# ConvFFN: seven of 22 channel chunks convolved on VectorE instead of TensorE

**Profile.** One profiled execution on the slowest core, in us unless ns is written; L12 is line 12 of the kernel. 1 busy time (PEld: TensorE's weight loads), 2 busy tenths in 40 slices (PEclk: granted clock), 3 DMA queues, 4 the chain that ended last, 5 costly groups with the idle time before them and its releaser, 6 DMA issues.

```text
span 2661.4 us, 37115 instructions; the slowest of 8 cores (2636.3 to 2661.4 us)
## 1 busy us (share of the span) xinstructions
PE 2309.7 (87%) x11524; PEld 1086.7 (41%) x11736; DVE 1330.8 (50%) x1785; ACT 1164.3 (44%) x1951; POOL 967.7 (36%) x1241
## 2 busy tenths in 40 slices
PE   2683589888899847999889999998998999999895
PEld 1441334333344313555434444443443444444342
DVE  2674757887888875777712222221442222222234
ACT  2565878887888861445422222221111222222111
POOL 1000022221222100222447766675225777766322
PEclk9896899999999978999989999999999999999998
DMA  9546299998765359899724343436863443433784
GB/s 180 143 135 187 59 182 151 156 146 143 127 123 115 83 103 298 258 269 281 224 70 109 93 109 97 112 96 211 275 218 102 110 111 94 108 92 93 227 276 131
DMA packets 285902, 405.62 MB, mean 152 GB/s; under 512 B 72048, under 2 KB 197872, under 8 KB 285456
## 3 DMA queue, kind: packets, MB, share of 16 engines
q1 hardware_dynamic: 188800, 277.28, 37.2%
q0 software_dynamic: 96912, 125.97, 24.4%
HBM read 285.23 MB, written 114.96 MB: 150 GB/s over the span
## 4 chain that ended last, share of the span: by engine, by line
PE 52%; SPq 3%; DMA 2%; issue 2%; DVE 1%; POOL 1%; ACT 1%; DVEq 0%; ACTq 0%; POOLq 0%
PE ps L1557 21%; PE ps L1598 11%; PE ps L1577 9%; PE ps L1263 4%; PE ps L1254 4%; SPq L1509 3%; PE ps L1247 2%; PE ps L1273 1%; DMA UT<-U 1%; DMA GG<-gate_s 1%; POOL PB L1740 1%; DMA RB<-r_s 0%; DMA PB<-P 0%; POOL out L1754 0%; DVE U L1667 0%
## 5 line engine op out<-in xcount | busy, mean ns | idle before, releaser
L1557 PE MATMUL ps<-H,rgn 128*128 128x512 bf16 (+1 forms) x3435 | 633.4, 343 | 25.4 <-DVE U L1667 17.3
L1557 PEld LDWEIGHTS ps<-H,rgn 128*128 128x128 bf16 x3520 | 302.6, 98 | 372.0 <-issue 36.8
L1728 POOL TENSOR_TENSOR DG<-I,FCQ 128x2048 bf16<-128x2048 bf16 x88 | 318.9, 3632 | 306.8 <-PE ps L1577 303.2
L1667 DVE CAST U<-ps 128x512 bf16<-128x512 f32 (+1 forms) x220 | 127.5, 597 | 502.0 <-PE ps L1557 302.0
L1624 ACT ACTIVATE U<-ps 128x512 bf16<-128x512 f32 (+1 forms) x220 | 110.6, 524 | 554.9 <-PE ps L1557 319.0
L1740 POOL DMA_DIRECT2D PB<-P x704 | 345.8, 500 | 14.1 <-DVE P L1710 8.4
L1577 PE MATMUL ps<-UT,DG 128*128 128x512 bf16 x1408 | 325.0, 388 | 13.3 <-DMA UT<-U 12.1
L1710 DVE SCALAR_TENSOR_TENSOR P<-ps,FBQ,GTG 128x512 bf16<-128x512 f32 x176 | 131.9, 750 | 221.6 <-PE ps L1577 212.2
L1577 PEld LDWEIGHTS ps<-UT,DG 128*128 128x128 bf16 x1408 | 134.1, 98 | 183.9 <-issue 21.3
L1654 ACT ACTIVATE GTG<-ps,FBQ 128x512 f32<-128x512 f32 x176 | 120.7, 687 | 189.4 <-DVE P L1710 140.1
L1355 POOL DMA_DIRECT2D x_s<-XQ x128 | 66.3, 530 | 334.2 <-DVE XQ L1338 332.5
(11 more groups left out here) (175 smaller groups left out, 3400.6 us busy)
## 6 DMA issues: line engine op xcount, KB each, us to landing
UT<-U SPq DMA_DIRECT2D x704, 70.1 KB, 2.1
gate_s<-GR SPq DMA_DIRECT2D x128, 256.0 KB, 8.2
GG<-gate_s SPq DMA_DIRECT2D x64, 512.0 KB, 5.8
rgn<-wu_s SPq DMA_DIRECT2D x44, 512.0 KB, 5.1
PB<-P POOLq DMA_DIRECT2D x704, 32.0 KB, 2.0
rgn<-wd_s SPq DMA_DIRECT2D x40, 512.0 KB, 6.0
wdh<-wd_s SPq DMA_DIRECT2D x40, 512.0 KB, 6.2
XA<-x SPq DMA_DIRECT2D x8, 2048.0 KB, 11.5
```

Source lines behind the costliest of these rows:

```text
L1557: ins = e.matmul(o, lhsT=w[:, kc, (c % 2) * 128:(c % 2) * 128 + 128], rhs=rhs, start=kc == 0, stop=kc == 7)
L1667: return e.tensor_copy(out=dst, in_=src)
L1728: e.tensor_tensor(out=DG[d % 3][:], in0=I32[:].unsqueeze(1).broadcast_to([128, 64, 32]), in1=FCQ[:, 2 * (s % 22) + wi, :].unsqueeze(2).bro ...
```

**Timings so far.**

- median time: 2656.01 us
- three runs: 2652.58, 2656.01, 2956.92 us
- span of the profiled execution, slowest core: 2661.4 us
- spans of the 8 cores: 2636.3 to 2661.4 us
- granted clock, mean by core: 0.958 to 0.965
- TensorE busy: 2309.7 us (87%)
- VectorE busy: 1330.8 us (50%)
- ScalarE busy: 1164.3 us (44%)
- GpSimd busy: 967.7 us (36%)
- chain that ended last, by engine: TensorE 52%, DMA queue of SyncE 3%, DMA 2%, VectorE 1%

**Task.**

```python
def dwconv2d(u, w, bias):
    c = u.shape[-1]
    y = lax.conv_general_dilated(u, w[:, :, None, :].astype(u.dtype), window_strides=(1, 1),
                                 padding="SAME", dimension_numbers=("NHWC", "HWIO", "NHWC"),
                                 feature_group_count=c)
    return y + bias
...
def conv_ffn(h, rows, w_up, conv_w, conv_b, w_down):
    b, n, _ = h.shape
    u = (h @ w_up).reshape(b, rows, n // rows, 2 * D_FF)
    u = dwconv2d(u, conv_w, conv_b).reshape(b, n, 2 * D_FF)
    gate, val = jnp.split(u, 2, axis=-1)
    return (jax.nn.gelu(gate) * val) @ w_down
```

**Patch.** In each half, chunks 0 to 6 (NDC = 7) are convolved on VectorE and chunks 7 to 21 (NPC = 15) as before. For the first kind ScalarE evicts `up` in raster order into DU (bf16, gate and value apart), VectorE makes nine shifted multiply-adds over 1024 tokens into an f32 accumulator, ScalarE applies gelu to the gate's accumulator in place, and VectorE writes the product straight to PB, with no turning DMAs. There are 14 pieces (chunk, half of its rows) in each half, and the order of work on every engine interleaves them with the 15 others: TensorE does `up`, `conv` of the chunk before, and the gate or value half of a VectorE chunk. All evictions of `up` are now on ScalarE. P has one buffer (a second for the last chunk). The copies that turn P are issued after each quarter. The scaling rows for the residual are loaded after the taps, in the space of the accumulators. The last down step goes tile by tile. The columns of w_up are reordered on the host, so that a panel holds gate and value of one chunk.

```diff
+NDC = 7
+NPC = 15
@@ TensorE
+        def up_half(half, i):
+            slot, full = panel_at["d", half, i // 2]
+            for n in range(5):
+                unit(d_unit(half, i, n), WUP[slot], full, slot, (i % 2,), n)
...
-            for c in range(22):
-                up(22 * half + c)
-                if c > 0:
-                    conv(22 * half + c - 1)
-            conv(22 * half + 21)
+            for i in range(2):
+                up_half(half, i)
+            for k in range(NPC):
+                up(half, k)
+                if k > 0:
+                    conv(half, k - 1)
+                if k + 2 < NHALF:
+                    up_half(half, k + 2)
+            conv(half, NPC - 1)
             for u in range(8):
-                down(half, u)
+                if half == 1 and u == 7:
+                    down_by_tile(half, u)
+                else:
+                    down(half, u)
@@ ScalarE
+            raster(half, 0)
+            if half == 1:
+                ends(0, 7)
+            raster(half, 1)
+            for k in range(NPC):
+                turned(half, k)
+                if k == 1 or k == NPC - 2:
+                    gate(half, k)
+                if k > 0:
+                    conv_gate(half, k - 1)
+                if k + 2 < NHALF:
+                    raster(half, k + 2)
+                if k == 0:
+                    gate(half, 0)
+                elif k + 1 < NPIECE - 1:
+                    gate(half, k + 1)
+            conv_gate(half, NPC - 1)
@@ VectorE
+        def tap(half, m, wi, n):
+            i, part = m // 2, m % 2
+            dr, dc = order[n]
+            src = DU[(2 * i + wi) % 3][:].rearrange("p (r c) -> p r c", c=64)
+            acc = (ACG[m % 2] if wi == 0 else ACV)[:].rearrange("p (r c) -> p r c", c=64)
+            w = TAP[:, i, wi, 3 * (dr + 1) + dc + 1:3 * (dr + 1) + dc + 2]
...
+            c0, c1 = max(0, -dc), 64 - max(0, dc)
+            r0 = 16 * part + half + dr
+            if n == 0:
...
+                ins = e.tensor_scalar(out=acc, in0=src[:, r0:r0 + 16, :], scalar1=w, scalar2=TAP[:, i, wi, 9:10], op0=ALU.mult, op1=ALU.add)
+            else:
+                q.wait_ge("t_tap", tap_base[half, m, wi, n - 1] + 1)
+                a = acc[:, lo:hi, c0:c1]
+                ins = e.scalar_tensor_tensor(out=a, in0=src[:, r0 + lo:r0 + hi, c0 + dc:c1 + dc], scalar=w, in1=a, op0=ALU.mult, op1=ALU.add)
...
+        def product(half, m):
...
+            for r in range(2):
+                e.tensor_tensor(out=o[:, r, :, 8 * part:8 * part + 8, :], in0=v[:, r], in1=g[:, r], op=ALU.mult).then_inc(*inc("t_out"))
...
+        def piece(half, m):
+            steps = []
+            for n in range(9):
+                if m + 1 < NPIECE:
+                    steps.append((m + 1, 0, n))
+                steps.append((m, 1, n))
+            before = len(steps) - 6 if m > 0 else len(steps)
+            for n, step in enumerate(steps):
+                if n >= before and n < before + 4:
+                    gated(half, m - 1, n - before)
+                tap(half, *step)
+            product(half, m)
...
+            for n in range(9):
+                tap(half, 0, 0, n)
+            for m in range(NPIECE):
+                piece(half, m)
+            for k in range(NPC - 2, NPC):
+                for g in range(4):
+                    gated(half, k, g)
```

More of the change, by code:

```diff
@@ L74, in build_program @@
     fbq_d = din("fbq", [128, 44, 4])
+    tap_d = din("taps", [128, NDC, 2, 10])
     i32_d = din("i32", [128, 32], BF16)
@@ L1233, in sp_b @@
         q.wait_ge("cv_wu", 256)
-        for i in range(4):
-            e.dma_start(out=RG[i][:].rearrange("p (kc c) -> p kc c", c=256), in_=wu_s[:, :, (i % 2 * 11 + i // 2) * 256:(i % 2 * 11 + i // 2 + 1) * 256]).then_inc(*inc(f"w{i}", 16))
+        for i, c in enumerate((NDC, NDC + 1, 0, 1)):
+            e.dma_start(out=RG[i][:].rearrange("p (kc c) -> p kc c", c=256), in_=wu_s[:, :, c * 256:(c + 1) * 256]).then_inc(*inc(f"w{i}", 16))
     def pe_b(q):
@@ L1403, in build_program @@
     UT = [al(f"UT{i}", [128, 2, 4, PL], BF16) for i in range(2)]
+    px_off = al.off + 4096
     P = [al(f"P{i}", [128, 4, 512], BF16) for i in range(2)]
     GTG = [al(f"GTG{i}", [128, 512], F32) for i in range(2)]
-    dn_end = al.off
+    DU = [Alloc(dn_off - 384 - 12288 + 4224 * ((i + 1) % 3))(f"DU{i}", [128, 33 * 64], BF16) for i in range(3)]
+    ACG = [Alloc(row_off)("ACG0", [128, 1024], F32), Alloc(px_off)("ACG1", [128, 1024], F32)]
+    ACV = Alloc(row_off + 4096)("ACV", [128, 1024], F32)
     al = Alloc(dn_off)
@@ L1426, in down_banks, with p_unit, d_unit, conv_no @@
         return [4 * (u % 2) + j for j in range(4)]
[L1428 to L1456, removed]
+    def p_unit(half, k, n):
+        return UNITS * half + 9 * k + 5 * (2 + min(k, NHALF - 2)) + n
+    def d_unit(half, e, n):
+        return UNITS * half + 9 * max(e - 1, 0) + 5 * e + n
+    def conv_no(half, k):
+        return NPC * half + k
+    def p_chunk(k):
+        return NDC + k
+    def p_buffer(k):
+        return 1 if k == NPC - 1 else 0
     panel_at, panel_after = {}, {}
@@ L1468, in build_program, with tap_count, up_panel @@
     for half_ in range(2):
-        for i_ in range(22):
-            place(("up", half_, i_ // 2, i_ % 2), i_ % 4, ("u_mm", u_use(22 * half_ + 2 * (i_ // 2) + 1, 8) + 1))
+        for k_ in range(NPC):
+            place(("p", half_, k_), k_ % 2, ("u_mm", p_unit(half_, k_, 8) + 1))
+        for i_ in range(NDC):
+            place(("d", half_, i_), 2 + i_ % 2, ("u_mm", d_unit(half_, 2 * i_ + 1, 4) + 1))
         for i_ in range(48):
             u_, g_ = i_ // 6, i_ % 6
-            place(("down", half_, u_, g_), (2, 3, 0, 1, 4, 5, 6, 7)[i_ % 8], ("d_mm", 22 * (8 * half_ + u_) + 4 * g_ + min(4, 22 - 4 * g_)))
+            place(("down", half_, u_, g_), (3, 2, 1, 0, 4, 5, 6, 7)[i_ % 8], ("d_mm", 22 * (8 * half_ + u_) + 4 * g_ + min(4, 22 - 4 * g_)))
+    def tap_count(half, m):
+        return 18 * NPIECE * half + (9 if m == 0 else 9 + 18 * m)
     def sp_g(q):
         e = q.e
-        def up_panel(half, cp, wi):
-            slot, _ = panel_at["up", half, cp, wi]
-            after = panel_after["up", half, cp, wi]
+        def up_panel(kind, half, i):
+            slot, _ = panel_at[kind, half, i]
+            after = panel_after[kind, half, i]
+            c = i if kind == "d" else p_chunk(i)
             if after:
                 q.wait_ge(*after)
-            if half == 0:
-                q.wait_ge("cv_wu", 256)
-            e.dma_start(out=WUP[slot], in_=wu_s[:, :, (wi * 11 + cp) * 256:(wi * 11 + cp + 1) * 256]).then_inc(*inc(f"w{slot}", 16))
+            e.dma_start(out=WUP[slot], in_=wu_s[:, :, c * 256:(c + 1) * 256]).then_inc(*inc(f"w{slot}", 16))
         def down_panel(half, u, g):
@@ L1493, in down_panel, with turn_u @@
             if slot >= 4:
-                q.wait_ge("v_mm", 176 * (half + 1))
-                q.wait_ge("v_p", 88 * (half + 1))
+                q.wait_ge("v_mm", 8 * NPC * (half + 1))
+                q.wait_ge("v_p", 4 * NPC * (half + 1))
             q.wait_ge("cv_wd", 352)
             e.dma_start(out=WDP[slot][:, 0:nc_, :], in_=wd_s[u % 2][:, 4 * g:4 * g + nc_, :]).then_inc(*inc(f"w{slot}", 16))
-        def turn_u(s):
-            for k in range(9):
-                u_done(q, u_use(s, k))
+        def turn_u(half, k):
+            s = conv_no(half, k)
+            q.wait_ge("u_act", p_unit(half, k, 8) + 1)
             q.wait_ge("v_mm", 8 * (s - 1))
@@ L1509, in turn_u, with residual_rows @@
                     e.dma_start(out=UT[s % 2][32 * p:32 * p + 32, :, g, :], in_=U[32 * g:32 * g + 32, :, p, :]).then_inc(*inc("u_dma", 16))
+        def residual_rows(half):
+            q.wait_ge("t_out", 2 * NPIECE * (half + 1))
+            e.dma_start(out=G2ROW[:], in_=row_s[1:2].broadcast_to([128, D])).then_inc(*inc("rows2", 16))
+            e.dma_start(out=FGROW[:], in_=fg_d.broadcast_to([128, D])).then_inc(*inc("rows2", 16))
         for half in range(2):
-            for wi in range(2):
-                if half == 1:
-                    up_panel(half, 0, wi)
-            for c in range(22):
[L1516 to L1521, removed]
+            if half == 1:
+                for i in range(2):
+                    up_panel("d", half, i)
+                    up_panel("p", half, i)
+            for k in range(NPC):
+                turn_u(half, k)
+                if k + 2 < NPC:
+                    up_panel("p", half, k + 2)
+                if k % 2 == 0 and k // 2 + 2 < NDC:
+                    up_panel("d", half, k // 2 + 2)
+            residual_rows(half)
             for g in range(4):
                 down_panel(half, 0, g)
-            q.wait_ge("u_mm", u_use(22 * half + 21, 8) + 1)
+            q.wait_ge("u_mm", UNITS * (half + 1))
             for u in range(8):
@@ L1533, in pe_g, with unit, up, conv @@
         e = q.e
[L1535 to L1561, removed]
+        def unit(use, panel, full, slot, wis, n):
```

(236 more changed lines are left out.)

105 lines of the change are left out of this document (43 added, 62 removed).

**Estimate beforehand.** The prediction took TensorE to bound the kernel where the change acts. From 2656 us it took 103 for removed matmuls, added 8 for late starts and took 3 at the end: 2558, rounded up to 2562 us, range 2538 to 2610.

**After the run.** The edit cost 1.2% of the run time.

The kernel with the change takes 2689.05 and 2692.99 us, against 2652.58 to 2659.25 us before: 1.012 times the time of before, 95% interval 1.0077 to 1.0162. It is slower by about 1.2%, where 2562 us was forecast. (In this and the other comparisons executions in which one die ran at a lower clock than the other are left out; they fall on kernels of both kinds.)

The account below looks back on a forecast made before the run.

Parts of the forecast that it names:

- TensorE bounds the stage: Where the change acts, TensorE was taken as the limit: busy 99.5 of 100 us, VectorE 27.
- 14 chunks without convolution matmuls remove 103 us: Convolution on TensorE: 7.39 us a chunk no longer spent on 14 chunks, so TensorE loses 103 us.
- A tap costs 1.25 us: VectorE's convolution: each of 18 taps of 1024 elements in a turn costs 1.25 us, 22.5 us together.
- The strongest way to the other side: VectorE's taps cost 1.8 us, a turn 37 us, the kernel about 2741 us; slower by over 2% had chance 0.06.
- VectorE's turn takes 27 us and fits below TensorE's 29: Loop turn: VectorE's taps, product and gated products take 27 us, hidden below TensorE's 29 with 2 us to spare.
- ScalarE has ample time for the evictions: Evictions in the loop turns: ScalarE has ample idle time to take them; no size in us was given.
- The clock holds at 1.00: Clock: expected to stay at 1.00, as it did with TensorE at 99% and VectorE at 78%.
- 5 to 10 us of TensorE idle at the late starts: Start of each half: VectorE starts late behind 9 first taps, idling TensorE 5 to 10 us in all; 8 summed.
- 3 us saved at the end: Last down step: done tile by tile, it saves perhaps 3 us.

**Why the prediction was wrong.**

It forecast 2562 us, a gain of 94 us; the kernel took 2689 to 2693 us, 1.2% more than before. **The main cause: while GpSimd builds a DG matrix (3.6 us, 60 times), VectorE's taps and products, which read only SBUF, stand still, and its work no longer fits in TensorE's turn.** With the builds left out after the first three of each half, and nothing else changed, the kernel took 2553 us, 0.9635 times the kernel before it was compared with, where the change took 1.012 times: a difference of about 129 us. VectorE's stretched time fell from 212.6 to 17.8 us. The same builds left out of the kernel before changed nothing that can be seen: 2653.15 us against 2649.65 to 2654.59.

Point by point:

- TensorE bounds the stage, and 14 chunks without convolution matmuls remove 103 us. This is right as a removal: the matmuls went from 325.0 to 235.3 us, and would be at 222.6 us at the clock of a kernel in which six of the nine taps were cut to one row of 64 elements (the kernel with short taps), 102 us less than before.
- A tap costs 1.25 us: right, the median is 1257 ns. The strongest way to the other side, a tap of 1.8 us because of its form, did not happen either.
- VectorE's turn takes 27 us and fits below TensorE's 29. This is the step that failed. It summed VectorE's instructions as if each ran alone. The sum itself was a little high: with the builds left out VectorE is busy for 24.3 us of a turn. But two builds fall in each turn, and each stops VectorE for 3.7 us. With them it is busy for 32.0 us of a turn, 7.7 us more, and above TensorE's 28.5. TensorE's turns came out at 28.5 and 37 to 44 us in alternation, 35 on average. The last 3 us are not VectorE's work; in them the engines wait for each other, see the next point. In the kernel with short taps all 60 builds stayed and VectorE had 19.8 us of work in a turn; every steady turn took 28.5 us but one of 29.0. The durations of before could not show the stop in this stage: there VectorE read PSUM, and its 42 gated products that overlapped a build took 751 ns, those that overlapped none 750.
- ScalarE has ample time for the evictions. By busy time it had, but its place in the order passed the delay on. In every second turn the eviction into DU waits for VectorE's product of the same turn, and TensorE waited 79.5 us for these evictions. TensorE's convolution then came late, and VectorE, already behind, waited in turn: over ten steady turns of the first half 14 us for convolutions and 8 us for DU, which is most of the 3 us a turn. With the builds gone TensorE's wait for these evictions was 6.3 us. So by an estimate from the turns, of the 6 us that a turn grew over the 29.0 it takes without builds, about half is VectorE's work above that time and half is this waiting handed round.
- The clock holds at 1.00. It held where TensorE was kept fed: 1.00 with TensorE at 99% and VectorE at 84% once the builds were gone. In the changed kernel it averaged 0.93 over 372 us of the first half. It fell as TensorE stood still: in the 16.7 us that hold its wait of 9.58 us the granted clock was 0.81, a mean of stretches at 2.4 and at 1.2 GHz, and the 88 matmuls behind the wait took 16.63 us, 2.0 us more than the 14.7 that the same 88 take in the kernel with short taps. Matmuls of `up` and convolution together are busy for 902.7 us after and 868.1 us with the builds gone, so about 35 of the 129 us are slower matmuls, not waits.
- 5 to 10 us of TensorE idle at the late starts: too small. Between the kernel without builds (2553 us) and the one with short taps (2517 us) lie 36 us, and the convolution stages of the first are 16 and 23 us longer. Without builds the first turn, from the first convolution to the second, takes 40.0 us in the first half and 48.8 in the second, where short taps need 28.5: 32 us for the two late starts. Most of the rest is ten turns of 29.3 to 29.8 us where 28.5 are possible.
- 3 us saved at the end: the last matmul starts 26.8 us before the end in the kernel before and 21.9 us in the one after, 5 us.
- A term was missing: the new order takes away TensorE waits. Before, TensorE waited 7.3 us ahead of the first convolution of the first half and 6.7 us ahead of that of the second; with three half-chunks of `up` put ahead of it these waits are gone. TensorE's idle time ahead of all matmuls of `up` and convolution fell from 25.4 + 13.3 us to 1.5 + 11.5 us in the kernel with short taps, 26 us, of which the two waits at the starts are 14. That kernel took 2517 us, 134 us less than the mean of before in that comparison (2651): 103 for the matmuls, 5 at the end, 26 of idle time. So the 2553 us without builds come near the forecast of 2562 by luck, by two errors that cancel: late starts four times as dear as the 8 us of the sum, and 26 us of idle time whose going was not seen.

That VectorE and GpSimd hold each other up is stated in the Trainium skill, SBUF — State Buffer, section "Who interferes with whom": "A DVE instruction with two SBUF inputs contends with a GpSimd instruction that reads SBUF". Its section "Summary: rules for kernel authors" adds that the one that issues second blocks until the first is done. By these rules a tap that comes behind a build stands still to the build's end, and the trace agrees: the stretched taps end 1.0 to 1.1 us after a build, less than their own 1.26 us. The first of these sections also holds that a VectorE instruction with at most one SBUF input, outside the modes in which it uses two ports, does not contend; the trace agrees for the gated product P, 744 ns with or without a build over it. The first tap, a TENSOR_SCALAR with one SBUF tile as input, is stopped all the same (4.1 to 7.2 us against 0.81); which mode it ran in no run shows.

What stays open: VectorE is stopped before the record of the second build of a turn begins, while GpSimd is ending its DMA issues. Eleven products of 0.69 us started 1.4 to 1.9 us ahead of that record and ended 0.56 us after the build. With these issues moved to SyncE the stretch per build fell from 3.7 to 2.9 us, so the issues, or what follows on them, have a part in it. Whether they hold VectorE up or the record of the build begins late was not told apart. How much of the waiting a fourth DU buffer would give back, with the builds as they are, was not tried.

**What to carry to other kernels.**

Before work moves to an engine with idle time, list what its neighbour does in the same turn and from which memory both read: beside a GpSimd build the product that read PSUM and one SBUF tile kept its 744 ns, while taps and products that read only SBUF stopped, at 3.7 us a build. A budget with 2 us of slack in 29 (it was 4 in truth, against 7.7 us of stops) has to count the durations under overlap, not those of an instruction alone. And where an in-order engine hands a delay on (here ScalarE, in every second turn), read the stage by turns: one turn of 28.5 and one of 37 to 44 us say more than a mean.

**What was not expected of the hardware.**

- A VectorE instruction beside a GpSimd TENSOR_TENSOR is not slowed but stopped: it ends a nearly fixed time after a build (1.0 to 1.1 us for a tap of 1.26 us, 0.56 us for a product of 0.69 us or a first tap), in all 56 cases of core 6. GpSimd's builds grow less, from 3.6 to at most 4.7 us.
- The first tap, a TENSOR_SCALAR with a single bf16 tile as input, is stopped too: its median is 812 ns, faster per element than the others, and it took 4080 to 7187 ns beside a build on core 6.
- Moving 480 copies from GpSimd's to SyncE's queue made the kernel slower by 1.4% (1.0261 against 1.012), because the down panels stand in the same queue: TensorE waited 23.8 us for them at the first down-projection and 18.9 us at the second.
